# Windowed attention of the second latent layer: fixed chunks of 512 scores, three accumulators, one denominator pass for two heads

**Profile.** One profiled execution on the slowest core, in us unless ns is written; L12 is line 12 of the kernel. 1 busy time (PEld: TensorE's weight loads), 2 busy tenths in 40 slices (PEclk: granted clock), 3 DMA queues, 4 the chain that ended last, 5 costly groups with the idle time before them and its releaser, 6 DMA issues.

```text
span 3040.7 us, 48250 instructions; the slowest of 8 cores (3034.4 to 3040.7 us)
## 1 busy us (share of the span) xinstructions
PE 2688.1 (88%) x15726; PEld 1456.8 (48%) x15726; DVE 1731.3 (57%) x2853; ACT 1681.7 (55%) x2264; POOL 844.1 (28%) x802
## 2 busy tenths in 40 slices
PE   3778999999999999888888999999677999867999
PEld 3333333346666664344444666666433444443444
DVE  3354222259838934668885883892445771455752
ACT  1456999946626615578883662661366440584430
POOL 2221000005514534342230542452000342210440
PEclk7888999999999999999999999999988999888999
DMA  9402531035585583021123558558704568341664
GB/s 185 47 6 30 82 56 29 1 39 74 62 85 70 72 83 25 11 42 29 29 36 45 75 62 85 70 67 83 199 16 56 70 74 84 42 57 15 83 71 89
DMA packets 382475, 185.15 MB, mean 61 GB/s; under 512 B 191560, under 2 KB 375832, under 8 KB 382232
## 3 DMA queue, kind: packets, MB, share of 16 engines
q0 software_dynamic: 365056, 151.01, 42.2%
q1 hardware_dynamic: 17176, 31.06, 3.1%
HBM read 317.31 MB, written 15.73 MB: 110 GB/s over the span
## 4 chain that ended last, share of the span: by engine, by line
PE 56%; DVE 15%; ACT 12%; issue 10%; DMA 4%; POOL 1%; DVEq 0%; SPq 0%; ACTq 0%; POOLq 0%
PE psall L982 30%; PE psall L1200 14%; ACT PT L1299 8%; DVE zt L1659 5%; PE psall L1068 4%; PE psall L1141 3%; PE psall L1159 2%; DMA xst<-xs 2%; DVE rl L1594 1%; DVE rl L1603 1%; PE psall L1080 1%; DMA ring<-w_in_even 1%; DVE rc L1599 1%; DVE PT L1582 1%; ACT tF L1259 1%
## 5 line engine op out<-in xcount | busy, mean ns | idle before, releaser
L982 PE MATMUL psall<-h,ring 128*128 128x343 bf16 (+2 forms) x5632 | 926.1, 327 | 20.6 <-ACT h L1334 16.3
L982 PEld LDWEIGHTS psall<-h,ring 128*128 128x128 bf16 x5632 | 548.4, 97 | 398.4 <-issue 28.2
L1342 ACT ACTIVATE zt<-psall,cwT 128x341 f32<-128x341 f32 (+2 forms) x616 | 439.7, 714 | 427.5 <-PE psall L982 272.0
L1299 ACT ACTIVATE PT<-psall,negB 128x1024 bf16<-128x1024 f32 (+2 forms) x464 | 589.5, 1345 | 75.7 <-PE psall L1141 66.6
L1779 POOL TENSOR_TENSOR actT<-zt,zt 128x341 bf16<-128x341 f32 (+2 forms) x308 | 344.8, 1120 | 501.7 <-ACT zt L1349 412.1
L1200 PE MATMUL psall<-actT,ring 128*128 128x341 bf16 (+2 forms) x2816 | 469.0, 328 | 11.9 <-POOL actT L1779 11.2
L1659 DVE SCALAR_TENSOR_TENSOR zt<-psall,cwT,zt 128x341 f32<-128x341 f32 (+2 forms) x616 | 411.2, 667 | 98.1 <-ACT zt L1342 97.8
L1661 DVE SCALAR_TENSOR_TENSOR zt<-psall,cwT,zt 128x341 f32<-128x341 f32 (+2 forms) x616 | 415.8, 675 | 67.9 <-DVE zt L1659 5.1
L1159 PE MATMUL psall<-PT,VA 128*128 128x512 bf16 (+3 forms) x1440 | 334.3, 344 | 55.5 <-DVE QA L1608 55.1
L1200 PEld LDWEIGHTS psall<-actT,ring 128*128 128x128 bf16 x2816 | 275.0, 98 | 203.9 <-issue 21.7
L1665 DVE SCALAR_TENSOR_TENSOR xT<-psall,modT,xT 128x342 f32<-128x342 f32 (+1 forms) x128 | 78.8, 617 | 353.9 <-PE psall L1200 353.8
(11 more groups left out here) (185 smaller groups left out, 2540.4 us busy)
## 6 DMA issues: line engine op xcount, KB each, us to landing
ring<-w_up POOLq DMA_DIRECT2D x132, 512.0 KB, 7.5
ring<-w_down POOLq DMA_DIRECT2D x48, 704.0 KB, 8.4
ring<-w_mod POOLq DMA_DIRECT2D x24, 1024.0 KB, 10.3
xst<-xs SPq DMA_DIRECT2D x16, 512.0 KB, 10.8
ys<-xst SPq DMA_DIRECT2D x16, 512.0 KB, 5.4
ring<-w_in_even POOLq DMA_DIRECT2D x4, 1024.0 KB, 19.0
ring<-w_in_odd POOLq DMA_DIRECT2D x32, 128.0 KB, 5.2
ring<-w_out_odd POOLq DMA_DIRECT2D x16, 256.0 KB, 6.7
```

The costliest lines, as they stand in the source:

```text
L982: last = mm(out, lhsT=l, rhs=r, start=(i == 0), stop=(i == len(pairs) - 1))
L1299: ac(out=b["PT"][s["x"] % 4][:, lo:hi], in_=score_banks(st, s["p"], lo, hi), func=AF.Exp, bias=negB[:, st.L:st.L + 1], scale=0.125).then_i ...
L1342: ac(out=zt(st, s["x"])[:, 0:ln], in_=bank5(s["m"])[:, 1:1 + ln] if st.S else pair(s["m"]), func=AF.Identity, bias=cwT[:, st.L, 3, jc:jc + ...
```

**Starting point.**

| what | value |
|---|---|
| median of 3 runs | 3045.22 us (3041.53 to 3350.59) |
| the profiled execution: its own time, its span on the slowest core | 3042.22 us, 3040.7 us |
| spans of the 8 cores | 3034.4 to 3040.7 us |
| busy over the span: PE, DVE, ACT, POOL | 88%, 57%, 55%, 28% |
| first score product of the changed stage | 1337.2 us |
| last DVE product of the stage (L1608), first product of the output projection | 1600.1 us, 1601.5 us |
| exponentials of the stage, ACT L1299 | 135.6 + 49.3 + 45.9 us busy (1024, 1536, 1408 columns) |
| reciprocals of the stage, DVE L1601 | 64 of 0.247 us |

**Reference program.**

```python
def window_attention_with_context(q, k, v, k_ctx, v_ctx, sink):
    ...
    def one_block(args):
        qi, bi = args
        ...
        local = (jnp.abs(kpos[None, :] - qpos[:, None]) <= WINDOW) & (kpos[None, :] >= 0) & (kpos[None, :] < t)
        mask = jnp.concatenate([local, ctx_mask], axis=1)
        return attend(qi, jnp.concatenate([kw, k_ctx], axis=1), jnp.concatenate([vw, v_ctx], axis=1), mask, sink)

def attend(q, k, v, mask=None, sink=None):
    s = jnp.einsum('bqhgd,bkhd->bhgqk', q, k, preferred_element_type=jnp.float32) * (HEAD_DIM ** -0.5)
    ...
    sk = jnp.broadcast_to(sink.astype(jnp.float32)[None, :, :, None, None], s.shape[:-1] + (1,))
    p = jax.nn.softmax(jnp.concatenate([s, sk], axis=-1), axis=-1)[..., :-1]
    return jnp.einsum('bhgqk,bkhd->bqhgd', p.astype(v.dtype), v)
```

**Change tried.** The stage no longer goes unit by unit. Each unit is a list of seven chunks of 512 score columns (two of the context, three of the band, two of the context), and all chunks form one sequence, which is packed without regard to units into two score slots in turn, one of three banks and one of two; a `mod` product takes the third bank of a wide slot. The exponential is taken once for a slot, over all its columns. The three banks that are left are three accumulators in turn. Both halves of a head pair follow each other, and the row groups are the outer loop. The denominator of each half is transposed by itself; the addition of the sink, the reciprocal and the transpose back are made once for both halves, on 128 partitions, and then come the two products. The mask of the band is made by chunk: 512 and 256 columns on VectorE, the third chunk on GpSimd. The products with the values lag the scores by three slots. (Left out below: the allocation of `espair`, and `finish` losing an argument.)

```diff
--- before.py
+++ after.py
@@ -159,14 +159,19 @@
     def full(kbs):
         return dict(banks=len(kbs), lo=0, hi=512 * len(kbs), mask=False, ch=[(kb, 0, 512, 512 * i) for i, kb in enumerate(kbs)])
 
-    if st.even:
-        kbs = [16, 17, 18, 19] + list(range(16))
-        return [full(kbs[i:i + 3]) for i in range(0, 20, 3)]
+    kbs = [16, 17, 18, 19] + list(range(16))
+    return [full(kbs[i:i + 3]) for i in range(0, 20, 3)]
+
+
+def chunks_windowed(rg):
+
+    def full(kb):
+        return dict(kbs=[(kb, 0, 512, 0)], mask=None)
+
     k0 = 4 * rg
-    band = [(k0 - 1, 0, 128, 0), (k0 + 1, 0, 384, 128), (k0, 0, 256, 512), (k0 + 3, 256, 256, 768), (k0 + 2, 128, 384, 1024), (k0 + 4, 384, 128, 1408)]
-    band = [b for b in band if 0 <= b[0] < 16]
-    local = dict(banks=3, lo=128 if rg == 0 else 0, hi=1408 if rg == 3 else 1536, mask=True, ch=band)
-    return [local, full([16, 17]), full([18, 19])]
+    band = [[(k0 + 1, 0, 384, 128), (k0 - 1, 0, 128, 0)], [(k0, 0, 256, 0), (k0 + 3, 256, 256, 256)], [(k0 + 2, 128, 384, 0), (k0 + 4, 384, 128, 384)]]
+    band = [dict(kbs=[k for k in kbs if 0 <= k[0] < 16], mask=j) for j, kbs in enumerate(band)]
+    return [full(16), full(17), *band, full(18), full(19)]
 
 
 SQ_FIRST = "adgadgad"
@@ -480,10 +485,10 @@
             units = []
             for hf in range(2):
                 for c in range(st.NQC):
-                    if S:
+                    if S and st.even:
                         for rg in range(4):
                             units.append(dict(c=c, hf=hf, q0=rg * 512, nq=512, groups=groups_latent(st, rg)))
-                    else:
+                    elif not S:
                         units.append(dict(c=c, hf=hf, q0=0, nq=1024, groups=[groups_context(i) for i in range(2)]))
             lag = 3 if S else 2
             done_units = {}
@@ -538,31 +540,50 @@
 
             if S and not st.even:
 
-                def slot_local(g):
-                    x, xf = o.tile("PTL", 2, ("p_pv", g))
-                    return x % 2, xf
-
-                def slot_ctx(i):
-                    def take(g):
-                        _, xf = o.tile(f"PTC{i}", 1, ("p_pv", g))
-                        return 2 + i, xf
-                    return take
-
-                back = None
-                for u in units + [None]:
-                    cur = []
-                    for i in range(3):
-                        if u:
-                            if i == 0:
-                                begin_unit(u)
-                            it = emit_att(u, u["groups"][i], i == 1, i == 0, slot_local if i == 0 else slot_ctx(i - 1))
-                            cur.append(it)
-                            if i == 1:
-                                o.add("mask", st=st, g=cur[0]["g"], x=cur[0]["x"], gr=cur[0]["gr"])
-                        if back:
-                            old = back[(1, 2, 0)[i]]
-                            finish(emit_pv(old), old["g"], [])
-                    back = cur
+                todo = []
+                for rg in range(4):
+                    for c in range(st.NQC):
+                        pair = dict(c=c, n=o.num("pair"), q0=rg * 512, nq=512)
+                        pair["two_back"] = pair["n"] - 2 if pair["n"] > 1 else None
+                        for hf in range(2):
+                            u = dict(c=c, hf=hf, q0=rg * 512, pair=pair)
+                            chs = chunks_windowed(rg)
+                            todo += [dict(u=u, kbs=ch["kbs"], mask=ch["mask"], first=i == 0, last=i == len(chs) - 1) for i, ch in enumerate(chs)]
+                every = 2 * len(todo) // 5 // 2 // len(ml1)
+                gi, at = 0, 0
+                while at < len(todo):
+                    wide = o.count["score"] % 2 == 0
+                    tail = o.num("mod") if wide and ml1 and gi // 2 % every == every - 1 else None
+                    chunks = todo[at:at + (3 if wide and tail is None else 2)]
+                    at += len(chunks)
+                    for ch in chunks:
+                        if ch["first"]:
+                            ch["u"]["n"] = o.num("unit")
+                    g = o.num("att")
+                    p, pf = o.tile("score", 2, ("a_x", g), *([("d_mod", (tail, 1))] if tail is not None else []))
+                    x, xf = o.tile("PT", 4, ("p_pv", g))
+                    o.add("watt", st=st, g=g, p=p, pf=pf, x=x, xf=xf, chunks=chunks)
+                    if tail is not None:
+                        ld = ml1.pop(0)
+                        o.need(ld)
+                        ld["done"] = ("p_mod", tail)
+                        o.add("mod", n=tail, L=ld["L"], blk=ld["blk"], ld=ld, bank=2, pf=())
+                    pend.append(dict(g=g, x=x, chunks=chunks))
+                    if len(pend) > lag or at >= len(todo):
+                        for old in [pend.pop(0)] if at < len(todo) else pend:
+                            for ch in old["chunks"]:
+                                if ch["first"]:
+                                    ch["u"]["acc"], ch["u"]["accf"] = o.tile("acc3", 3, ("d_f", (ch["u"]["n"], "f")))
+                            o.add("wpv", st=st, **old)
+                            for ch in old["chunks"]:
+                                if ch["last"]:
+                                    o.add("den", st=st, u=ch["u"])
+                                    if ch["u"]["hf"] == 0:
+                                        upper = ch["u"]
+                                    else:
+                                        o.add("pair", st=st, pair=ch["u"]["pair"], us=(upper, ch["u"]))
+                    o.add("masks", st=st, g=g, x=x, chunks=chunks)
+                    gi += 1
             else:
                 for u in units:
                     begin_unit(u)
@@ -913,6 +935,12 @@
         at = 3072 + 512 * (a % 2) if st.S else 2048 + 1024 * (a % 2)
         return flat[:, at:at + (512 if st.S else 1024)]
 
+    def acc3(a):
+        return flat[:, 2560 + 512 * (a % 3):3072 + 512 * (a % 3)]
+
+    def slot32(p, lo, hi):
+        return flat[:, 1536 * (p % 2) + lo:1536 * (p % 2) + hi]
+
     def score_banks(st, p, lo, hi):
         at = (1536 if st.S else 1024) * (p % 2)
         return flat[:, at + lo:at + hi]
@@ -1126,6 +1154,39 @@
                 for g in range(4):
                     i = mm(aux_bank(s["a"])[:, g * 128:(g + 1) * 128], lhsT=vq(s)[:, g * 128:(g + 1) * 128], rhs=wsT[:, g, :], start=True, stop=True)
                 i.then_inc(*sg["p_vb"].mark((s["n"], "pm")))
+            elif k == "watt":
+                st = s["st"]
+                b = buf[(st.grp, st.L)]
+                pe.wait_ge(sg["g_ktb"], (st.grp, st.L, "low"))
+                pe.wait_ge(sg["d_ktb"], (st.grp, st.L))
+                for name, key in s["pf"]:
+                    pe.wait_ge(sg[name], key)
+                for j, ch in enumerate(s["chunks"]):
+                    u = ch["u"]
+                    src = b["KT"] if u["hf"] else b["KTb"]
+                    for kb, c0, ncol, pc in ch["kbs"]:
+                        i = mm(slot32(s["p"], 512 * j + pc, 512 * j + pc + ncol), lhsT=src[:, u["c"] // 4, kb * 128:(kb + 1) * 128],
+                               rhs=b["QA"][:, u["c"], u["q0"] + c0:u["q0"] + c0 + ncol], start=True, stop=True)
+                i.then_inc(*sg["p_s"].mark(s["g"]))
+            elif k == "wpv":
+                b = buf[(s["st"].grp, s["st"].L)]
+                pe.wait_ge(sg["a_x"], s["g"])
+                for j, ch in enumerate(s["chunks"]):
+                    u = ch["u"]
+                    if ch["mask"] is not None:
+                        pe.wait_ge(sg["g_m" if ch["mask"] == 2 else "d_m"], (s["g"], j))
+                    if ch["first"]:
+                        for name, key in u["accf"]:
+                            pe.wait_ge(sg[name], key)
+                    v0 = 64 * u["hf"]
+                    for n, (kb, c0, ncol, pc) in enumerate(ch["kbs"]):
+                        i = mm(acc3(u["acc"])[:, c0:c0 + ncol], lhsT=b["VA"][:, kb, u["c"] // 4, v0:v0 + 128],
+                               rhs=b["PT"][s["x"] % 4][:, 512 * j + pc:512 * j + pc + ncol], start=ch["first"] and n == 0, stop=ch["last"] and n == len(ch["kbs"]) - 1)
+                    if ch["last"]:
+                        i.then_inc(*sg["p_pv"].mark(("u", u["n"])))
+                    elif j == len(s["chunks"]) - 1:
+                        i.then_inc(*sg["p_pv"].mark())
+                sg["p_pv"].now[s["g"]] = sg["p_pv"].n
             elif k == "att":
                 st, u = s["st"], s["u"]
                 b = buf[(st.grp, st.L)]
@@ -1145,9 +1206,6 @@
                 st, u, ch = s["st"], s["u"], s["gr"]["ch"]
                 b = buf[(st.grp, st.L)]
                 pe.wait_ge(sg["a_x"], s["g"])
-                if s["gr"]["mask"]:
-                    pe.wait_ge(sg["d_m"], s["g"])
-                    pe.wait_ge(sg["g_m"], s["g"])
                 if s["first"]:
                     for name, key in u["accf"]:
```

(74 more changed lines are left out.)

**Outcome.** The kernel needs nearly the same time, 0.19% less.

The changed kernel takes 3040.91 us against 3045.33 us (medians of 21 runs each). The ratio is 0.9981, with a 95% interval of 0.9973 to 0.9989: it is faster, by about 0.2% or 5.8 us. Forecast were 3032 us and 13 us less. Ratio and interval leave out executions in which the cores of one die were granted a lower clock and took longer; on the chip of the first four experiments nearly all were of that kind, so there only the stage is compared.

The account below looks back on a forecast made before the run. VectorE was taken to bound the stage, then ScalarE: 238 us of exponentials, 1.5 us before, 5.5 us behind and 6 us of gaps make about 251 us, 13 us less. Forecast 3032 us, 8 in 10 between 3024 and 3046 us.

Parts of the forecast that it names:

- The stage: From its first score product to the output projection: 264 us before, about 251 us after, 13 us less.
- The limit before: In the stage, VectorE sets the pace: TensorE idles 34 us for its products, ScalarE some 20 us for scores.
- The limit after: In the stage, ScalarE ends last next: about 182 exponentials, 83 at 1.54 us and 99 at 1.11 us, together 238 us.
- The gaps: ScalarE's gaps in the stage: 6 us, with an accumulator free about 3.5 us after its pair and wanted after 3.7 us.
- ahead of the first exponential: Start of the stage, before ScalarE's first exponential: 1.5 us.
- behind the last: End of the stage, after the last exponential: about 5.5 us for remaining products, transposes and final multiplies.
- the first layer's attention: Another part of the kernel, cited to show that ScalarE can run at nine tenths or more with such slots.
- The start of the stage: First score product of the stage, from which the prediction counted 264 us to the output projection.
- less than the sum: VectorE in the stage: 46 us of denominator work removed, masks give back a few us, about 175 us left.
- The total: Whole kernel: later stages keep their length, so the stage's 13 us give 3032 us.

Follow-up runs that it names:

- the first four experiments: Changed kernel with denominators made per head again: stage 272.9 us; without modulation products: 253.6 to 254.0; without VectorE's masks: 253.0 to 253.5; without both: 246.4 to 246.8.

**Why the prediction was wrong: right limits, but the gaps on ScalarE sized at 6 us were 19.**

The main cause of the small gain: the change takes VectorE's denominators off the path, but ScalarE's exponentials, which are not reduced, stand close behind with 234.7 us of a stage of 261.9 us, and ScalarE then waits 19.1 us between them. It waits because masks and modulation sums come late behind the 3.74 us chain of each finished pair in VectorE's queue, and because of the eight modulation products themselves, each 0.94 us of TensorE's time and a bank less for scores. The proof: with the value products only one slot later, all work kept, the stage went from 261.7 to 255.8 us and TensorE's wait for masks from 8.2 to 0.6 us; with masks and modulation products left out ScalarE's idle time fell from 19.0 to 3.6 us while TensorE was busy for a larger share than before.

**The limit before was read rightly.** VectorE set the pace: TensorE waited 34 us for finished accumulators before and 2.6 us after. With the denominators made for each head again and the rest of the change kept, the stage took 272.9 us instead of 261.7 us.

**The limit after was named rightly.** 182 exponentials were forecast and 183 found, at the durations of before. From the first to the last of them 253.8 us passed, 19.1 us of them idle, so ScalarE's own time is 234.7 us. 238 us were forecast, and the durations do sum to 238.3 us. But at 91 of the 182 handovers an exponential begins some 0.1 us before the one ahead of it ends in the records, 9.3 us in all, and the gaps of up to 0.15 us at the others give back 5.7 us.

**The gaps were the step that failed.** ScalarE's waiting was put at 6 us and was 19.1 us. The sum, on the slowest core, where the stage measured 261.9 us:

| term | forecast, us | measured, us |
|---|---|---|
| ahead of the first exponential | 1.5 | 1.4 |
| exponentials | 238 | 234.7 |
| ScalarE idle between them | 6 | 19.1 |
| behind the last | 5.5 | 6.7 |
| stage after | 251 | 261.9 |
| stage before | 264 | 267.3 on that kernel's slowest core, 266.6 on average |

The forecast asked whether an accumulator would come free in time, and found that it is free 3.5 us behind the end of its pair and wanted after 3.7 us. That was nearly right: the chain took 3.74 us, and the wait is only 2.6 us in all. The forecast said that masks queue behind that chain, but gave them no price. They had a tighter deadline: a mask is wanted three slots, about 4 us, behind the step in which a pair ends, and it comes after a chain of 3.74 us and its own time. TensorE waited for it in 13 places, 8.0 us in total. In seven of these the mask itself also took 0.79 to 1.25 us beside GpSimd's mask, where an undisturbed one takes 0.28 to 0.43 us; by these durations some 3.6 of the 8.0 us would go without that, an estimate. Eight modulation products were counted only as narrower slots. Their 0.94 us each on TensorE and the wait for their sums, up to 1.62 us, were left out. Leaving the products out gave 7.8 us, placing them away from a pair's end 2.8 us.

The forecast also pointed at the first layer's attention, where ScalarE is busy for nine tenths or more of a slice. But a share of 90% leaves room for over 20 us of idle time in a stage of this length, and 90% is what ScalarE reached here (220.4 of 245 us). So that row did not support 6 us.

**The start of the stage was read 3 us late**, which hid 3 us of the stage before. This error made the forecast gain smaller, not larger.

**VectorE was relieved by less than the sum.** The denominators shrank by 49.6 us (transposes back from 45.2 to 22.8, additions from 31.0 to 11.5, reciprocals from 15.8 to 8.1), where 46 were forecast. But with a denominator for each head in the changed kernel the additions took 15.8 us and not 31.0 us, so only 34 us of it are the sharing; why the additions got shorter stays open. The masks gave back 15.8 us (44.6 to 60.4 us), where a few were forecast. Cutting them in two is not what costs this: undisturbed, the pieces take 0.28, 0.36 and 0.43 us (256, 384 and 512 columns), 44 us for all 128. The rest, about 16 us, falls on the 24 masks that began while one of GpSimd's was running, against 1 of 64 before. All in all VectorE was busy for 191 us of the stage (228 us before), where 175 us were forecast; 175 us fit the 214.7 us of the stretch of 245 us, less 46 us and with a few for the masks, and not the whole stage. VectorE stopped being the limit even so.

**What the rest of the change does:** packing, three accumulators and the new order without the shared denominators are 6.3 us slower than the kernel before. Together they were not the source of the gain.

**The total follows the stage.** The stage gave 4.9 us, the medians differ by 4.4 us and the ratio is worth 5.8 us; the remaining stages did not change beyond the spread of the cores (2770 us before and 2771 us after, on average over the cores).

**What to carry to other kernels.**

When an engine is relieved, ask two things of it: how long the next engine needs by itself, and what small work the relieved one must still deliver by a deadline. Here VectorE, busy for only 75%, still stalled the others, as a chain of 3.7 us stood ahead of work that was wanted after 4 us. One more buffer and one more slot of lag cost a few lines and gave 5.9 us here, more than the whole change had given; and moving rare extra work, a product every 22 slots, away from the chain in its reader's queue gave 2.8 us.

**What the runs showed of the hardware.**

A mask on VectorE is held up by GpSimd's mask if that one is already running when it begins, and not if GpSimd's begins later. From the order of time of the changed kernel, where a row of VectorE is a mask of 512 columns and one of 256 behind it:

```profile
1507.73 0.63 DVE L1655 TENSOR_TENSOR PT<-PT,strip 128x512 bf16<-128x512 bf16 x2
1508.12 1.26 POOL L1866 TENSOR_TENSOR PT<-PT,strip 128x512 bf16<-128x512 bf16 x1 [3.13 <-ACT PT L1363]
...
1510.73 1.59 DVE L1655 TENSOR_TENSOR PT<-PT,strip 128x512 bf16<-128x512 bf16 x2 [1.62 <-ACT PT L1363]
1510.77 1.40 POOL L1866 TENSOR_TENSOR PT<-PT,strip 128x512 bf16<-128x512 bf16 x1 [1.40 <-ACT PT L1363]
```

In the first case the mask of 256 columns began at 1508.07 us, 0.05 us before GpSimd's, and took 0.285 us. In the second it began at 1511.07 us, 0.30 us behind GpSimd's, and took 1.243 us; it ended 0.14 us behind it. So the two masks take 0.63 us in one case and 1.59 us in the other. On this core 23 of the 24 masks that began while GpSimd's was running took 0.51 to 1.26 us, and none of the 33 that were running when GpSimd's began took over 0.43 us. The Trainium skill (SBUF — State Buffer, section "Who interferes with whom") says that a VectorE instruction with two inputs in SBUF contends with a GpSimd instruction that reads SBUF, and that the order of issue decides who is held up. This trace agrees with both by the 0.285 and 1.243 us. No run here kept the two engines' masks apart, so what this costs the stage stays open.

A transpose or a reciprocal over 128 partitions took as long as one over 64 (0.712 and 0.706 us, 0.253 and 0.247 us), so joining two heads halved that work. The addition of the sink had no such fixed time: 0.246 and 0.484 us over 64 partitions in two kernels, 0.358 and 0.568 us over 128 in two others, and no run shows why.
